# Token pairs for the Z gate and the per-head RMS statistics in a hybrid encoder block

### Which function is being tuned?

```python
    (q, k, v, z_a, lr_f, lr_b, b_gate, c_gate, h_c, z_c) = jnp.split(proj, idx, axis=-1)
...
    o = o_fwd + o_bwd
    o = o * lax.rsqrt(jnp.mean(o * o, axis=-1, keepdims=True) + EPS) * gla_norm_g.astype(f32)
    y_a = o.transpose(0, 2, 1, 3).reshape(bsz, s, GLA_V_W)
    y_a = (y_a * jax.nn.silu(z_a.astype(f32))).astype(h.dtype)
```

### What was edited?

Z now runs for two tiles at once, on even tiles: sixteen matmuls fill a bank of 512 columns, and each activation and the product t2z handle 512 columns. The sum of squares is still taken per tile, but the Ln and Exp behind it run once per pair on two columns, in the odd tile's step, followed by both scalings t1z and both products ytok. The transposes Y come three tiles late instead of two, and the rings of buffers grow to match.

```diff
@@ -480,10 +480,13 @@
             kor = Ring([(sb("kout%d" % i, [128, 128], BF16, p3), T("kout%d" % i)) for i in range(5)])
             atr = Ring([(sb("attm%d" % i, [128, 256], BF16, p3), T("attm%d" % i)) for i in range(3)])
             pbt7a = T("pb7a"); pbt7b = T("pb7b")
-            sgr3 = Ring([(sb("sgz%d" % i, [128, 256], F32, p3), T("sgz%d" % i)) for i in range(2)])
+            sgr3 = Ring([(sb("sgz%d" % i, [128, 512], F32, p3), T("sgz%d" % i)) for i in range(2)])
             t1r3 = Ring([(sb("t1z%d" % i, [128, 256], F32, p3), T("t1z%d" % i)) for i in range(2)])
-            t2r3 = Ring([(sb("t2z%d" % i, [128, 256], F32, p3), T("t2z%d" % i)) for i in range(2)])
-            ytr = Ring([(sb("ytok%d" % i, [128, 256], BF16, p3), T("ytok%d" % i)) for i in range(4)])
+            t2r3 = Ring([(sb("t2z%d" % i, [128, 512], F32, p3), T("t2z%d" % i)) for i in range(2)])
+            statp = sb("statp", [128, 48], F32, p3)
+            spr = Ring([((statp[:, 6 * i:6 * i + 2], statp[:, 6 * i + 2:6 * i + 4], statp[:, 6 * i + 4:6 * i + 6]), T("statp%d" % i))
+                        for i in range(8)])
+            ytr = Ring([(sb("ytok%d" % i, [128, 256], BF16, p3), T("ytok%d" % i)) for i in range(5)])
             ysr = Ring([(sb("ystg%d" % i, [128, 2, 512], BF16, p3), T("ystg%d" % i)) for i in range(2)])
             qscale = 128.0 ** -0.5
 
@@ -636,26 +639,31 @@
                           reads=[pbt[ba], t_mask], writes=[t_at])
                     att_of[n] = (attm, t_at)
 
-                def Z_stage(n):
-                    ch = slice(n * 128, (n + 1) * 128)
-                    bz_ = 3 + (n % 2)
-                    for k in range(KC):
-                        sc.op("pe", lambda e, k=k: e.matmul(pb[bz_][:, 0:256], lhsT=hT[:, k, ch], rhs=wz[:, k, :],
-                                                            start=(k == 0), stop=(k == KC - 1)),
-                              reads=[t_wz, t_hT[n]], writes=[pbt[bz_]], signal=(k == KC - 1))
+                def Z_pair(n):
+                    bz_ = 3 + ((n // 2) % 2)
+                    for j in range(2):
+                        ch = slice((n + j) * 128, (n + j + 1) * 128)
+                        for k in range(KC):
+                            sc.op("pe", lambda e, k=k, j=j, ch=ch: e.matmul(
+                                pb[bz_][:, j * 256:(j + 1) * 256], lhsT=hT[:, k, ch], rhs=wz[:, k, :],
+                                start=(k == 0), stop=(k == KC - 1)),
+                                reads=[t_wz, t_hT[n + j]], writes=[pbt[bz_]], signal=(k == KC - 1))
                     sg, t_sg = sgr3.next()
                     t2, t_t2 = t2r3.next()
-                    sc.op("act", lambda e: e.activation(out=sg[:], in_=pb[bz_][:, 0:256], func=AF.Exp, scale=-1.0),
+                    sc.op("act", lambda e: e.activation(out=sg[:], in_=pb[bz_][:, :], func=AF.Exp, scale=-1.0),
                           reads=[pbt[bz_]], writes=[t_sg])
                     sc.op("act", lambda e: e.activation(out=sg[:], in_=sg[:], func=AF.Ln, bias=1.0, scale=1.0),
                           reads=[t_sg], writes=[t_sg])
                     sc.op("act", lambda e: e.activation(out=sg[:], in_=sg[:], func=AF.Exp, scale=-1.0),
                           reads=[t_sg], writes=[t_sg])
-                    sc.op("dve", lambda e: e.tensor_tensor(out=t2[:], in0=pb[bz_][:, 0:256], in1=sg[:], op=ALU.mult),
+                    sc.op("dve", lambda e: e.tensor_tensor(out=t2[:], in0=pb[bz_][:, :], in1=sg[:], op=ALU.mult),
                           reads=[pbt[bz_], t_sg], writes=[t_t2])
-                    z_of[n] = (t2, t_t2)
-
-                def O_stage(n, sfbf, t_sf):
+                    z_of[n] = (t2[:, 0:256], t_t2)
+                    z_of[n + 1] = (t2[:, 256:512], t_t2)
+
+                pair_stat = {}
+
+                def O_mm(n, sfbf, t_sf):
                     ch = slice(n * 128, (n + 1) * 128)
                     g = n // 4
                     bo = 1 + (n % 2)
@@ -668,16 +676,32 @@
                           reads=[t_qk[g], t_sbs[n]], writes=[pbt[bo]], signal=False)
                     sc.op("pe", lambda e: e.matmul(pb[bo][:, 0:256], lhsT=qf[:, ch], rhs=sfbf[:], start=False, stop=True),
                           reads=[t_qk[g], t_sf], writes=[pbt[bo]])
-                    rstd, ts = rms_rstd(pb[bo][:, 0:256], [pbt[bo]], 256, junk[:, 0:256])
-                    t1, t_t1 = t1r3.next()
-                    ytok, t_yt = ytr.next()
-                    t2, t_t2 = z_of.pop(n)
-                    sc.op("dve", lambda e: e.scalar_tensor_tensor(out=t1[:], in0=pb[bo][:, 0:256], scalar=rstd, in1=gng[:],
-                                                                  op0=ALU.mult, op1=ALU.mult),
-                          reads=[pbt[bo], ts, t_gng], writes=[t_t1])
-                    sc.op("pool", lambda e: e.tensor_tensor(out=ytok[:], in0=t1[:], in1=t2[:], op=ALU.mult),
-                          reads=[t_t1, t_t2], writes=[t_yt])
-                    y_of[n] = (ytok, t_yt)
+                    if n % 2 == 0:
+                        pair_stat[n // 2] = spr.next()
+                    (ss2, ln2, rs2), ts = pair_stat[n // 2]
+                    j = n % 2
+                    sc.op("act", lambda e: e.activation(out=junk[:, 0:256], in_=pb[bo][:, 0:256], func=AF.Square,
+                                                        accum_out=ss2[:, j:j + 1]),
+                          reads=[pbt[bo]], writes=[t_junk, ts])
+
+                def O_fin(n0):
+                    (ss2, ln2, rs2), ts = pair_stat.pop(n0 // 2)
+                    sc.op("act", lambda e: e.activation(out=ln2, in_=ss2, func=AF.Ln, bias=EPS, scale=1.0 / 256),
+                          reads=[ts], writes=[ts])
+                    sc.op("act", lambda e: e.activation(out=rs2, in_=ln2, func=AF.Exp, scale=-0.5),
+                          reads=[ts], writes=[ts])
+                    for j in range(2):
+                        n = n0 + j
+                        bo = 1 + (n % 2)
+                        t1, t_t1 = t1r3.next()
+                        ytok, t_yt = ytr.next()
+                        t2, t_t2 = z_of.pop(n)
+                        sc.op("dve", lambda e, bo=bo, j=j, t1=t1: e.scalar_tensor_tensor(
+                            out=t1[:], in0=pb[bo][:, 0:256], scalar=rs2[:, j:j + 1], in1=gng[:], op0=ALU.mult, op1=ALU.mult),
+                            reads=[pbt[bo], ts, t_gng], writes=[t_t1])
+                        sc.op("pool", lambda e, ytok=ytok, t1=t1, t2=t2: e.tensor_tensor(out=ytok[:], in0=t1[:], in1=t2, op=ALU.mult),
+                              reads=[t_t1, t_t2], writes=[t_yt])
+                        y_of[n] = (ytok, t_yt)
 
                 def S_stage(n, ktok, t_kt, s_old, t_so):
                     g = n // 4
@@ -729,16 +753,18 @@
                         sf_of[n + 2] = (sfn_, t_sfn_)
                     if n + 1 < NT:
                         A_stage(n + 1)
-                    Z_stage(n)
+                    if n % 2 == 0:
+                        Z_pair(n)
                     sfb_, t_sfb_ = sf_of.pop(n)
-                    O_stage(n, sfb_, t_sfb_)
-                    if n >= 2:
-                        Y_stage(n - 2)
+                    O_mm(n, sfb_, t_sfb_)
+                    if n % 2 == 1:
+                        O_fin(n - 1)
+                    if n >= 3:
+                        Y_stage(n - 3)
                     if ko_ is not None:
                         kq[n + LK] = K_tr(ko_[0], ko_[1], pbh[6][:, 0:128], pbt[6])
-                if NT >= 2:
-                    Y_stage(NT - 2)
-                Y_stage(NT - 1)
+                for m in range(max(NT - 3, 0), NT):
+                    Y_stage(m)
                 if h + 1 < 4:
                     load_z(h + 1)
             sc.wait_all("pool", [b[1] for b in ysr.bufs])
```

### What does the profiler show before the change?

The page is one execution under the profiler, slowest core; times in us unless marked ns, Lnnn a source line. Parts: engine busy times, 40 slices in busy tenths (PEclk is TensorE's granted clock), DMA queues, the critical chain, the costliest instruction groups (busy, mean ns, idle before and its releaser), DMA issues.

```text
span 1605.3 us, 28673 instructions; the slowest of 8 cores (1600.1 to 1605.3 us)
## 1 busy us (share of the span) xinstructions
PE 1327.7 (83%) x7458; PEld 693.7 (43%) x7536; DVE 854.6 (53%) x1688; ACT 805.0 (50%) x2077; POOL 387.6 (24%) x637
## 2 busy tenths in 40 slices
PE   3678999999998857788777877878768783899997
PEld 2333444444443424555245542555426552344443
DVE  4565445545452566477754768457684672233333
ACT  4664333333332356488755878458775683122221
POOL 3111433233322210244112430134301341000000
PEclk9789999999999979899999999989999997899999
DMA  9741962133034000200102001020100004667672
GB/s 179 143 131 41 127 84 36 18 53 53 27 27 66 1 27 1 23 26 22 27 1 27 28 22 21 1 34 22 41 1 1 15 21 133 227 202 258 196 262 106
DMA packets 95451, 109.58 MB, mean 68 GB/s; under 512 B 46848, under 2 KB 79648, under 8 KB 94144
## 3 DMA queue, kind: packets, MB, share of 16 engines
q0 software_dynamic: 56176, 36.43, 15.4%
q1 hardware_dynamic: 39120, 71.32, 14.2%
HBM read 93.15 MB, written 37.75 MB: 82 GB/s over the span
## 4 chain that ended last, share of the span: by engine, by line
PE 61%; ACT 12%; DVE 11%; issue 10%; DMA 3%; DVEq 1%; SPq 1%; POOL 1%; ACTq 0%; POOLq 0%
PE pb L424 25%; PE pb L771 14%; PE pb L547 7%; PE pb L643 4%; ACT junk L293 3%; PE pb L566 3%; DVE cumf L509 2%; DMA xt<-x 2%; PE pb L701 2%; DVE kf L538 1%; DVE qb L535 1%; DVE ktok L568 1%; PE pb L686 1%; ACT Eb L519 1%; ACT stat L295 1%
## 5 line engine op out<-in xcount | busy, mean ns | idle before, releaser
L424 PE MATMUL pb<-hT,wc 128*128 128x512 bf16 x2002 | 457.0, 387 | 20.8 <-DVE bz L444 15.6
L424 PEld LDWEIGHTS pb<-hT,wc 128*128 128x128 bf16 x2048 | 201.8, 99 | 262.3 <-issue 33.6
L771 PE MATMUL pb<-wo,yt 128*128 128x512 bf16 x1003 | 225.7, 386 | 25.9 <-DMA yt<-yT_scratch 24.9
L436 ACT ACTIVATE sg<-pb 128x512 f32<-128x512 f32 x64 | 38.2, 597 | 270.4 <-DVE t L393 166.9
L771 PEld LDWEIGHTS pb<-wo,yt 128*128 128x128 bf16 x1024 | 101.0, 99 | 150.4 <-issue 32.8
L547 PE MATMUL pb<-wv,hT 128*128 128x256 bf16 x1024 | 139.4, 282 | 9.6 <-PE pb L547 1.4
L678 POOL TENSOR_TENSOR ytok<-t1z,t2z 128x256 bf16<-128x256 f32 x128 | 93.2, 729 | 218.3 <-DVE ystg L707 139.6
L643 PE MATMUL pb<-wz,hT 128*128 128x256 bf16 x1024 | 138.3, 280 | 0.0
L293 ACT ACTIVATE junk<-r 128x1024 bf16<-128x1024 f32 x32 | 33.8, 1057 | 201.0 <-DVE r L775 201.0
L444 DVE TENSOR_TENSOR bz<-pb,sg 128x512 f32<-128x512 f32 x64 | 44.2, 690 | 140.0 <-ACT sg L440 140.0
L547 PEld LDWEIGHTS pb<-wv,hT 128*128 128x128 bf16 x1024 | 98.3, 100 | 39.9 <-issue 26.7
(11 more groups left out here) (118 smaller groups left out, 2201.1 us busy)
## 6 DMA issues: line engine op xcount, KB each, us to landing
xt<-x SPq DMA_DIRECT2D x32, 512.0 KB, 4.5
yt<-yT_scratch SPq DMA_DIRECT2D x32, 512.0 KB, 11.3
x<-x SPq DMA_DIRECT2D x32, 512.0 KB, 6.5
out<-r POOLq DMA_DIRECT2D x32, 512.0 KB, 3.2
wc<-w_in POOLq DMA_DIRECT2D x32, 256.0 KB, 11.8
yT_scratch<-yc SPq DMA_DIRECT2D x8, 1024.0 KB, 5.8
yT_scratch<-ystg SPq DMA_DIRECT2D x32, 256.0 KB, 2.1
wout_bf<-w_out POOLq DMA_DIRECT2D x4, 1024.0 KB, 37.5
```

The source lines that it names most:

```text
L424: sc.op("pe", lambda e, part=part, k=k, b0=b0, g=g, wc=wc: e.matmul(pb[b0 + part][:, :], lhsT=wc[:, k, part, :], rhs=hT[:, k, g * 512:(g + ...
L771: sc.op("pe", lambda e, bank=bank, c=c, tt=tt, half=half, yt=yt: e.matmul(pb[bank][:, :], lhsT=yt[:, c, tt * 128:(tt + 1) * 128], rhs=wo[: ...
```

### How long did it take before?

| what | value |
|---|---|
| time, median of 3 runs | 1607.55 us (1606.87 to 1608.9) |
| profiled execution, its own time | 1606.8 us |
| profiled execution, span of its slowest core | 1605.3 us |
| PE busy | 1327.7 us, 83% of the span |
| DVE busy | 854.6 us, 53% |
| ACT busy | 805.0 us, 50% |
| POOL busy | 387.6 us, 24% |
| forward loop of the first head, 676 to 769 us: PE, DVE, ACT, POOL busy | 76.02, 62.33, 70.77, 35.77 us of 93.00 |
| granted PE clock in that stretch | 0.96 |

### Did it help?

Run time went up by 5.8%.

Over ten runs of each, the kernel after the change takes 1701.66 us (median) and the kernel before 1607.88 us. Three of these twenty runs, two of them of the kernel after, were disturbed and over 2% longer than their like, and are left out of the comparison. The other eight of the kernel after lie between 1699.35 and 1702.37 us. The ratio is 1.058, with a 95% interval of 1.0569 to 1.0591: 94 us, or 5.8%, slower. The forecast of 1657 us had the direction and not the size.

A forecast was written before the change was run, and what follows sets the result against it. It took a ring through ScalarE, VectorE and TensorE to bound the forward loop: 5.75 us of terms plus about 0.5 of hops, 6.25 against 5.43 us a pair, over 4 x 16 pairs about 51 us more: 1657 us, range 1636 to 1676.

The forecast's parts named there:

- the longer ring: Forward token loop of the four heads: a pair's round through ScalarE, VectorE and TensorE grows from 5.43 to 6.25 us, about 51 us.
- The ring's terms: Parts of the new round per pair: activations, t2z, four operations, step to Z and Z matmuls, 5.75 us; with hops 6.25.
- The activations: ScalarE, each pair: three 512-wide activations, 0.60 + 0.63 + 0.63 us of the round.
- the product: VectorE, each pair: the 512-wide t2z, 0.69 us of the round, taken from a like product.
- the four operations behind it: VectorE, behind t2z: ystg, ktok, the state update and attm, 1.06 us of the round.
- the step to Z: From the end of attm on VectorE to TensorE's Z matmuls: 0.25 us of the round.
- the hops: Passing into ScalarE, between dependent activations and into VectorE: about 0.5 us of the round, an estimate.
- The sixteen Z matmuls: TensorE, each pair: some 1.89 us of the round, from 1.03 us for eight.
- statistics and scalings: Pair's statistics and t1z in the forward loop: they fall under the wait for Z and cost nothing.
- The way to a faster kernel: TensorE runs on past late t2z; t1z's 0.46 us wait per two tokens goes, 29 us, giving 1578 us; faster 0.09.

### Why the direction was right and the size wrong

A round below is one pair of tiles in a head's forward loop. The kernel before took 5.43 us for it, the kernel after 6.51 us in an ordinary round and over 7.5 us in a long one. Of the 93.8 us lost, the larger part, some 52 us, is the longer ring; 20.7 us are TensorE's clock and 20.2 us a wait inside the Z matmuls.

**The main cause: an in-order queue closed a longer ring.** This step of the forecast was right. The change puts the 512-wide product of z and its sigmoid at the head of VectorE's queue, ahead of the staging copy, the key copy, the state update and the mask product that TensorE needs for the next pair. The product can't run until three 512-wide activations have, and these not until sixteen matmuls have. TensorE runs out of work and sits idle for 2.07 us a pair. The proof is the run with the batching left as it is, and only two instructions placed elsewhere: with the product put behind those four operations, and the scaled key of the odd tile's step put ahead of the activations, the kernel took 1577.1 us, against 1701.66 us with the change as made and 1608 us before. What cost the time was not the batching of Z and the statistics together, but the place of the batched work in the program order. (The Trainium skill, "TensorE: Matmul & The Clock Gate", in the section "Architectural detail: the array is 16× 32×32, not 1× 128×128", calls the queues of ScalarE and VectorE strictly first in, first out. The trace of the kernel after agrees: of the four operations behind the product none ran before it, in any pair, though VectorE waited 2.91 us for it in the median pair.)

**The ring had a second entry that the forecast did not see.** It named VectorE's queue only. The scaled key of the odd tile's step stands in ScalarE's queue behind the same three activations. With the product alone moved, TensorE waited at that key's transpose, 1.76 us in most rounds; the ordinary round fell only from 6.51 to 5.99 us, and the time to 1676.38 us. This did not falsify the number, since in the kernel as changed the first entry ends last, but it would have misled anybody who repaired only the one.

**The ring's terms were right but for one, and here a step failed.** The forecast summed 6.25 us a round; ordinary rounds took 6.51. The activations, the product, the four operations behind it and the step to Z came out as summed, and the hops took 0.44 us where 0.5 was estimated. (The 51 us of the forecast, added to 1607.55, give 1659 us, two more than it states.) The sixteen Z matmuls were put at 1.89 us, from 1.03 for eight, and took 2.22: the second eight wait for the signal of the first eight, as both write one bank. With one signal for all sixteen they took 1.91 us. By itself that edit gave nothing (1700.54 us), because more rounds ran at the low clock, 28 instead of 15. With the clock held up by filler matmuls it saved 20.2 us of the kernel's time (1680.94 to 1660.77).

**The clock was left out altogether, and this step failed too.** The forecast took every matmul at full clock and gave no reason for it. After an idle stretch of 2.07 us the granted clock was 0.50 of full speed, 1.2 GHz, and the sixteen matmuls took 3.20 us instead of 2.22. That struck 15 of 60 rounds; in the profiled execution they are 17.3 us longer than ordinary ones. Filling the idle time with 1024 useless matmuls brought the clock in the loop back to 1.00 and the kernel from 1701.66 to 1680.94 us, 20.7 us. (The Trainium skill, "TensorE: Matmul & The Clock Gate", says in Part 1, "What's actually happening", that the throttled clock is the default and activity releases it; the filler, where more work gave less time, agrees.)

**The sum closes.** Of the 93.8 us, 20.7 are the clock and 20.2 the wait between the halves. With both taken out, the kernel still takes 1660.77 us, 52.2 us more than the kernel before in the runs beside it; the last 0.7 us is the difference between two medians of the kernel before. The forecast had 0.8 us a pair for 64 pairs, 51 us, for the longer ring, and this is what was left for it: with both taken out the mean round was 6.22 us, 0.8 more than before. The agreement is a little better than the terms deserve, since the remainder also holds a longer first Z block and longer last transposes of each head (in the first head 7.2 us from the last sigmoid's start to the next head's first matmuls, against 4.6).

**The batching of the statistics was not free.** The forecast said that statistics and scalings fall under the wait for Z and cost nothing. In the ring as changed they do, but batched alone, with Z per tile, they made the kernel 37 us slower (1645.78 us), part of it by a lower clock (0.91 in the first head's loop): the output matmuls of the next even tile waited 1.54 us in most pairs for the bank that the delayed scaling reads.

**The way to a faster kernel was priced but not followed.** The forecast gave 1578 us for the case in which TensorE ran on past the late product. With the two placements changed it was 1577.1 us; that the numbers are so close is chance. The forecast reckoned with the 0.46 us that VectorE's scaling waits for its statistics, and counted it once in two tiles; in the trace before it stands in front of the scaling of every tile, so the same argument would have given twice the saving. The measured round is 0.63 us shorter than before, 4.80 against 5.43.

The next scaling in the trace before, between the two that the forecast read, with the same wait:

```profile
725.64 0.48 DVE L675 SCALAR_TENSOR_TENSOR t1z<-pb,stat,gng 128x256 f32<-128x256 f32 x1 [0.46 <-PE pb L643]
```

### What carries over to other kernels?

When operations are batched, go through each engine's queue in program order and ask what now stands behind the batched ones, and move what the next block needs ahead of them; here two such places were worth 125 us together, and the one that was moved alone 25. When the repair of one queue gives less than it should, look at what TensorE waits for next: the second entry is often in another engine's queue. A new idle stretch on TensorE is to be priced with the matmuls after it at half the clock in part of the rounds (here 15 to 28 of 60), and a step that only shortens the busy part may give nothing while the idle time stays.

### What was not expected of the hardware?

- With an idle stretch of TensorE of 2.07 us in each round of 6.51 us, the granted clock was 0.50 in a quarter of the rounds (15 of 60). The same idle stretch beside a shorter busy part, with one signal for the Z matmuls, gave it in 28 of 60, and the 0.3 us saved in each round was lost again: 1700.54 against 1701.66 us. A shorter idle stretch did not cure it: with the product moved it was 1.76 us in most rounds of 5.99 us, and 21 of 60 rounds were over 7 us.
- Sixteen useless matmuls in each pair, 1.91 us of TensorE's time, made the kernel 21 us faster.
- Two groups of eight matmuls into two halves of one bank, the second waiting for the signal of the first on the same engine, took 2.22 us instead of 1.91.
